# Near-history decays by a backward scan in place of key levels, and another engine for one weight split

### Which function is being tuned?

```python
def gla_chunk(S, q, k, g, v):          # g = log of the decays
    G = jnp.cumsum(g, axis=2)
    ...
    o = jnp.einsum('nhts,nhsv->nhtv', A, v) + jnp.einsum('nhtd,nhdv->nhtv', q * jnp.exp(G), S)
    G_last = G[:, :, -1:, :]
    S_new = jnp.exp(G_last[:, :, 0, :])[..., None] * S + jnp.einsum('nhsd,nhsv->nhdv', k * jnp.exp(G_last - G), v)
    return o, S_new
```

### What was edited?

Instead of raising the history's keys through seven levels, VectorE scans each head's 186 decays backward in place (a running product from the last position to the first), and GpSimd multiplies the keys by the shifted result once. The tree of sums is built for the core's own 256 positions alone. The flag is now read from the whole product (greater than zero) instead of from a sum of logs, its matmul stands before the second query unit instead of the third, and the total of the logs is computed only in the branch that needs it. The low half of the third gate unit (unit 14) is split by GpSimd instead of VectorE, behind the memsets and the small products, and that of unit 12 and 13 still by GpSimd, now behind the one product.

```diff
--- before.py
+++ after.py
@@ -35,7 +35,6 @@
 HEADS = 4
 D_FF = 2816
 EPS = 1e-6
-EXP_ZERO = -110.0
 Q_SCALE = float(P) ** -0.5
 WINDOWS = (2, 4, 8, 16)
 KD = D_MODEL // P
@@ -84,8 +83,9 @@
 
 LEVELS = 7
 HEADS_X = HEADS * XW
-TREE = tuple(2 * HEADS_X - (2 * HEADS_X >> l) for l in range(LEVELS))
-TREE_END = TREE[-1] + (HEADS_X >> LEVELS - 1)
+HEADS_OWN = HEADS * OWN
+TREE = (0,) + tuple(HEADS_X + HEADS_OWN - (2 * HEADS_OWN >> l) for l in range(1, LEVELS))
+TREE_END = TREE[-1] + (HEADS_OWN >> LEVELS - 1)
 C_IDENT = 0
 C_ONES = C_IDENT + P
 C_TRI = C_ONES + P
@@ -171,7 +171,7 @@
         with nc.sbuf_tensor("o_all", [P, 4 * HEADS, M], F32) as o_all:
             pass
         keys = sb("keys", [P, HEADS, XW])
-        tree = sb("tree", [P, TREE_END + 28])
+        tree = sb("tree", [P, 2 * HEADS_X])
         gate_decay = sb("gate_decay", [P, HEADS, XW])
         v_tok, v_small, v_hist = sb("v_tok", [P, 2, D_POOL]), sb("v_small", [P, D_POOL]), sb("v_hist", [P, 2, D_POOL])
         s_hist = sb("s_hist", [P, HEADS, P])
@@ -192,11 +192,13 @@
         var, rtmp = (tree[:, (5 + i) * XW:(6 + i) * XW] for i in range(2))
         lns = [[tree[:, HEADS_X + (2 * r + i) * XW:HEADS_X + (2 * r + i + 1) * XW] for i in range(2)] for r in range(2)]
 
-        def sums(l):
-            n = XW >> l
-            return tree[:, TREE[l]:TREE[l] + HEADS * n].rearrange("p (h n) -> p h n", h=HEADS)
-
-        log_f = sums(0)
+        log_f = tree[:, 0:HEADS_X].rearrange("p (h n) -> p h n", h=HEADS)
+
+        def own_sums(l):
+            if l == 0:
+                return log_f[:, :, HIST:]
+            return tree[:, TREE[l]:TREE[l] + (HEADS_OWN >> l)].rearrange("p (h n) -> p h n", h=HEADS)
+
         few0 = few[:, 0:24].rearrange("p (h n) -> p h n", h=HEADS)
         few1 = few[:, 24:36].rearrange("p (h n) -> p h n", h=HEADS)
         few2 = few[:, 36:40].rearrange("p (h n) -> p h n", h=HEADS)
@@ -338,7 +340,7 @@
                 return False
             if u < U_G or U_UP <= u < U_UP + 2:
                 return True
-            return u % 2 == 0 and u not in (U_G, U_UP + 2)
+            return u % 2 == 0 and u not in (U_G, U_G + 2, U_UP + 2)
 
         def low_count(u):
             return sum(low_on_dve(i) == low_on_dve(u) for i in range(u + 1))
@@ -377,7 +379,7 @@
 
 
         STAT_STEP = 1
-        FLAG_AT = 2
+        FLAG_AT = 1
         B_F, B_V, B_STAT, B_TOTAL = (0, 1, 2, 3), (4, 5, 6, 7), 7, 4
         B_Q, B_G = (0, 1, 2, 3), (4, 5, 6, 7)
         B_KHIST, B_SHIST, B_FEW = (2, 3), 2, 3
@@ -418,17 +420,13 @@
         def siblings(t, l):
             return [d.broadcast_to([P, HEADS, d.shape[2], 2 ** l]) for d in pairs(t)]
 
-        def own_sums(l):
-            return sums(l)[:, :, HIST >> l:]
-
-        def hist_sums(l):
-            return sums(l)[:, :, 0:HIST >> l]
-
         def own_decays(l):
             return own_sums(l) if l else gate_decay[:, :, HIST:]
 
-        def hist_decays(l):
-            return hist_sums(l) if l else gate_decay[:, :, 0:HIST]
+
+        def backward(t):
+            last = t[:, OLD - 1:OLD]
+            return bass.AP(last.tensor, last.offset, [list(last.ap[0]), [-1, OLD]])
 
         def take_branch(engine, name, zero):
 
@@ -1396,6 +1394,13 @@
                 own.settle()
                 v.scalar_tensor_tensor(out=u, in0=u, scalar=lb[:, 2, h:h + 1], in1=r, op0=ALU.mult, op1=ALU.mult).then_inc(k_ready, 1)
 
+            def hist_products(h):
+
+                dve.wait_ge(decay_ready, h + 1)
+                run = backward(gate_decay[:, h, :])
+                own.mark(v.tensor_tensor_scan(out=run, data0=run, data1=one.broadcast_to([P, OLD]), initial=1.0, op0=ALU.mult,
+                                              op1=ALU.mult))
+
             clamp(0)
             clamp(1)
             log_gate(0)
@@ -1409,31 +1414,27 @@
             log_gate(2)
             log_gate(3)
             key_gate(2)
+            hist_products(0)
+            hist_products(1)
             lo(9)
+            key_gate(3)
             dve.wait_ge(f_sum, HEADS)
-            old_small = log_f[:, :, OLD:HIST]
-            own.mark(v.tensor_copy(few0, old_small))
+            hist_products(2)
+            hist_products(3)
             own.settle()
-            dve.wait_ge(decay_ready, HEADS)
-            own.mark(v.memset(old_small, 0.0))
-            key_gate(3)
+            v.tensor_scalar(flag[:, :].unsqueeze(2), gate_decay[:, :, 0:1], 0.0, None, ALU.is_gt).then_inc(flag_ready, 1)
+            own.mark(v.tensor_copy(few0, log_f[:, :, OLD:HIST]))
             own.settle()
             for l in range(1, LEVELS):
                 if l > 1:
                     dve.wait_ge(tree_ready, l - 1)
-                left, right = pairs(sums(l - 1))
-                v.tensor_tensor(sums(l).unsqueeze(3), left, right, ALU.add).then_inc(tree_ready, 1)
+                left, right = pairs(own_sums(l - 1))
+                v.tensor_tensor(own_sums(l).unsqueeze(3), left, right, ALU.add).then_inc(tree_ready, 1)
             dve.wait_ge(tree_ready, LEVELS - 1)
             left, right = pairs(own_sums(LEVELS - 1))
             v.tensor_tensor(few7.unsqueeze(3), left, right, ALU.add).then_inc(tree_ready, 1)
-            last_sums = hist_sums(LEVELS - 1)
-            own.mark(v.tensor_tensor(total[:, :].unsqueeze(2), last_sums[:, :, 0:1], last_sums[:, :, 1:2], ALU.add))
-            own.settle()
-            own.mark(v.tensor_tensor(total[:, :].unsqueeze(2), total[:, :].unsqueeze(2), last_sums[:, :, 2:3], ALU.add))
-            own.settle()
             own.mark(v.tensor_tensor(few1.unsqueeze(3), few0.rearrange("p h (n t) -> p h n t", t=2)[:, :, :, 0:1],
                                      few0.rearrange("p h (n t) -> p h n t", t=2)[:, :, :, 1:2], ALU.add))
-            v.tensor_scalar(flag[:, :], total[:, :], EXP_ZERO, None, ALU.is_ge).then_inc(flag_ready, 1)
             own.settle()
             v.tensor_tensor(few2, few1[:, :, 0:1], few1[:, :, 1:2], ALU.add).then_inc(tree_ready, 1)
             dve.wait_ge(k_ready, HEADS)
@@ -1566,7 +1567,6 @@
             v.tensor_tensor(query_own, q_t[:, :, SMALL:M], own_decays(0), ALU.mult).then_inc(query_ready, 1)
             reach_keys(4)
             take_gate(0)
-            lo(14)
             reach_keys(5)
             take_gate(1)
             reach_keys(6)
@@ -1700,6 +1700,8 @@
                 rest_order.mark(v.tensor_tensor(nlb[:, :], hl1[:, :], hl1[:, :], ALU.subtract))
                 rest_order.settle()
                 v.tensor_scalar(nlb[:, :], nlb[:, :], -1.0, None, ALU.add).then_inc(nlb_ready, 1)
+                rest_order.mark(v.tensor_reduce(total[:, :], log_f[:, :, 0:OLD], mybir.AxisListType.X, ALU.add))
+                rest_order.settle()
                 for h in range(HEADS):
                     last = v.tensor_scalar(hacc[:, h * P:(h + 1) * P], ident, total[:, h:h + 1], None, ALU.mult)
                 last.then_inc(hist["acc"], 1)
@@ -1744,19 +1746,13 @@
             few_of = lambda t: t.rearrange("p h (n t) -> p h n t", t=2)
             (k_l, k_r), (k1_l, k1_r) = ((few_of(t)[:, :, :, 0:1], few_of(t)[:, :, :, 1:2]) for t in (k_few[:, :, :], k1_few))
             d0_l, d0_r = few_of(few0)[:, :, :, 0:1], few_of(few0)[:, :, :, 1:2]
-            own.mark(G.memset(keys[:, :, OLD:HIST], 0.0))
-            own.settle()
-            for l in range(LEVELS - 1):
-                pool.wait_ge(decay_ready, HEADS + min(l, 2))
-                left = blocks(keys[:, :, 0:HIST], l)[0]
-                own_step(G.tensor_tensor(left, left, siblings(hist_decays(l), l)[1], ALU.mult))
-                if l == 0:
-                    lo(12, 13)
-            last_decays = hist_sums(LEVELS - 1)
-            for stop, block_of in ((64, 1), (128, 2)):
-                left = keys[:, :, 0:stop]
-                G.tensor_tensor(left, left, last_decays[:, :, block_of:block_of + 1].broadcast_to([P, HEADS, stop]), ALU.mult).then_inc(hist_keys, 1)
-                pool.wait_ge(hist_keys, block_of)
+            G.memset(keys[:, :, OLD:HIST], 0.0).then_inc(hist_keys, 1)
+            pool.wait_ge(hist_keys, 1)
+            pool.wait_ge(flag_ready, 1)
+            old_keys = keys[:, :, 0:OLD - 1]
+            G.tensor_tensor(old_keys, old_keys, gate_decay[:, :, 1:OLD], ALU.mult).then_inc(hist_keys, 1)
+            lo(12, 13)
+            pool.wait_ge(w_lo_pool, low_count(U_G + 1))
 
             pool.wait_ge(hist_done, 1)
             G.memset(hist_tok[64:P, 1, :], 0.0).then_inc(rows_padded, 1)
@@ -1769,6 +1765,7 @@
             own.mark(G.tensor_tensor(kd[:, :, 0:2], k1_few[:, :, 0:2], few1[:, :, 1:2].broadcast_to([P, HEADS, 2]), ALU.mult))
             own.settle()
             G.tensor_copy(kd[:, :, 2:SMALL], k1_few[:, :, 2:SMALL]).then_inc(few_keys, 1)
+            lo(U_G + 2)
             pool.wait_ge(q_taken, HEADS)
             own_step(G.tensor_tensor(q0_few, q_t[:, :, 0:SMALL], few0, ALU.mult))
```

### Where does the old version spend its time?

One profiled execution on the slowest core, in us unless ns is written; L12 is line 12 of the kernel. 1 busy time (PEld: TensorE's weight loads), 2 busy tenths in 40 slices (PEclk: granted clock), 3 DMA queues, 4 the chain that ended last, 5 costly groups with the idle time before them and its releaser, 6 DMA issues.

```text
span 360.6 us, 6492 instructions; the slowest of 8 cores (357.3 to 360.6 us)
## 1 busy us (share of the span) xinstructions
PE 336.5 (93%) x2566; PEld 325.7 (90%) x2566; DVE 247.5 (69%) x357; ACT 190.2 (53%) x299; POOL 226.0 (63%) x217
## 2 busy tenths in 40 slices
PE   3999998958999999999999999999999999999980
PEld 2997888958999899999899999999999999999970
DVE  3797888982778867868798988988787764131204
ACT  3872896651732354774556556565465555444320
POOL 1002004997599537686899999999979776545402
PEclk9999999998999999999999999999999999999995
DMA  7983923721314017565545555555555565555103
GB/s 196 304 266 113 254 106 116 201 66 60 116 61 117 9 11 240 177 193 163 199 141 184 185 181 188 187 176 174 177 175 177 177 182 180 181 186 181 34 2 124
DMA packets 19231, 55.53 MB, mean 154 GB/s; under 512 B 3958, under 2 KB 5622, under 8 KB 19196
## 3 DMA queue, kind: packets, MB, share of 16 engines
q1 hardware_dynamic: 17312, 54.63, 48.0%
q10 hardware_dynamic: 1884, 0.43, 0.8%
HBM read 53.34 MB, written 1.70 MB: 153 GB/s over the span
## 4 chain that ended last, share of the span: by engine, by line
PE 74%; POOL 8%; issue 8%; DVE 6%; ACT 2%; DMA 1%; SPq 0%; DVEq 0%; POOLq 0%; ACTq 0%
PE ps L500 73%; POOL w_both L369 3%; POOL keys L1752 2%; DMA w_raw<-in_weights 1%; POOL keys L1758 1%; DVE conv L1664 1%; DVE x L1689 1%; POOL act_f L1852 1%; DVE w_both L369 1%; DVE tree L1231 1%; DVE rstd L1235 1%; ACT conv L1163 0%; DVE conv L1667 0%; POOL late L1773 0%; DVE wv_lo L369 0%
## 5 line engine op out<-in xcount | busy, mean ns | idle before, releaser
L500 PE MATMUL ps<-h_hi,w_both 128*128 128x262 f32 (+1 forms) x896 | 166.9, 287 | 3.0 <-DVE w_both L369 1.7
L500 PEld LDWEIGHTS ps<-h_hi,w_both 128*128 128x128 f32 x896 | 140.1, 191 | 3.6 <-issue 2.4
L369 POOL TENSOR_TENSOR w_both<-w_raw,w_both 128x1024 fp32r<-128x1024 f32 x43 | 107.1, 2494 | 53.5 <-DVE keys L1374 31.4
L500 PE MATMUL ps<-h_lo,w_both 128*128 128x262 f32 (+1 forms) x448 | 128.2, 286 | 0.0
L352 ACT CAST w_both<-w_raw 128x1024 fp32r<-128x1024 f32 x86 | 88.7, 1039 | 20.7 <-DMA w_raw<-in_weights 20.7
L500 PEld LDWEIGHTS ps<-h_lo,w_both 128*128 128x128 f32 x448 | 85.8, 191 | 0.0
L369 DVE TENSOR_TENSOR w_both<-w_raw,w_both 128x1024 fp32r<-128x1024 f32 x43 | 61.2, 1426 | 31.5 <-ACT w_both L352 31.4
L500 PE MATMUL ps<-act_hi,w_both 128*128 128x262 f32 x352 | 64.4, 284 | 0.0
L500 PEld LDWEIGHTS ps<-act_hi,w_both 128*128 128x128 f32 x352 | 54.6, 189 | 0.0
L500 PE MATMUL ps<-act_lo,w_both 128*128 128x262 f32 x176 | 50.0, 284 | 0.0
L1664 DVE SCALAR_TENSOR_TENSOR conv<-ext,vec,conv 128x262 f32<-128x262 f32 x22 | 29.4, 1334 | 17.9 <-ACT conv L1163 17.9
(11 more groups left out here) (213 smaller groups left out, 491.4 us busy)
## 6 DMA issues: line engine op xcount, KB each, us to landing
w_raw<-in_weights SPq DMA_DIRECT2D x92, 512.0 KB, 4.2
x<-in_x_win SPq DMA_DIRECT2D x1, 1048.0 KB, 12.7
w_raw<-in_weights SPq DMA_DIRECT2D x4, 256.0 KB, 6.2
x_raw<-in_x_win SPq DMA_DIRECT2D x4, 224.0 KB, 5.9
x_raw<-in_x_win SPq DMA_DIRECT2D x2, 448.0 KB, 9.7
out_y<-x SPq DMA_DIRECT2D x2, 393.0 KB, 3.3
tab<-in_tables SPq DMA_DIRECT2D x1, 288.0 KB, 12.3
out_y<-x SPq DMA_DIRECT2D x1, 262.0 KB, 4.1
```

The costliest lines, as they stand in the source:

```text
L369: v.tensor_tensor(unit_lo(u), unit_raw(u), unit_hi(u).bitcast(F32), ALU.subtract).then_inc(done, 1)
L500: return nc.tensor.matmul(out, lhs, rhs, start=first, stop=last)
```

### How fast was the old version?

| | us |
|---|---|
| median of 3 runs | 362.87 |
| lowest, highest | 362.68, 363.23 |
| the profiled execution | 362.56 |
| its span on the slowest core, core 6 | 360.6 |
| spans of all cores | 357.3 to 360.6 |
| TensorE busy, share of the span | 336.5, 93% |
| VectorE busy | 247.5, 69% |
| GpSimd busy | 226.0, 63% |
| ScalarE busy | 190.2, 53% |

### What happened to the run time?

Faster: a run takes 1.3% less time than it did.

The kernel after takes 358.69 us (median of 4 runs), the kernel before in the same runs 363.05 us. The ratio is 0.987, with a 95% interval of 0.984 to 0.990. A repetition of the same kernel gave 358.61 us beside 362.93 us, 0.989 (0.987 to 0.991). By the ratios the change is worth 4.0 to 4.8 us. One of the first four runs lay at 390.45 us, with one die at a lower clock throughout; the ratios leave it out, and the median of the three others is 358.27 us.

What follows compares the result with a forecast made beforehand. TensorE was taken as the bounding engine, its gaps setting the time. From 362.9 us, 4.3 us for earlier gate units and 1.0 us for the clock were subtracted, giving 357.6 us, range 355.8 to 360.4 us.

Steps and rivals of the forecast that it cites:

- The wait before the transposes: TensorE's 3.72 us idle before the history keys' transposes goes: one GpSimd product, estimated 3.7 us, makes keys final near 64 us.
- The third and fourth gate units: Their matmuls start near 75.3 instead of 78.30 us and near 80.9 instead of 85.22 us: 4.3 us gained.
- relief for VectorE: VectorE loses a split around the gate units; no size given. GpSimd takes the third unit's split, some 2.5 us.
- Scans, tree and flag: Scans 0.5 us each, tree saving 1.1 us, sums of totals 0.3 us, earlier flag stall: about 0.5 us net lost.
- The clock: Granted clock 0.87 over 13 us from 78 us costs 1.7 us; 1.0 us of it counted as gained.
- the wait ahead of the fourth gate unit: TensorE idles 1.32 us before the unit at 85.22 us, whose low half GpSimd splits late; start expected near 80.9 us.
- 4.3 + 1.0: Forecast gain: 4.3 us from earlier gate units, net of the 0.5 us loss, plus 1.0 us of the clock.

### Why was the prediction right, and where it was off?

**The main cause** of the 4.3 us is that TensorE no longer waits for GpSimd's seven-level product cascade before it transposes the history's keys. The time from the first scores to the transposes fell from 5.48 to 1.79 us on the mean of the eight cores, and with that idle stretch went the fall of TensorE's clock behind it, which had cost 2.0 us on that mean: 0.55 us in the transposes, 1.10 us in the third gate unit and 0.38 us in the fourth, each over its length at full clock. (On two of the eight cores the clock fell only in the fourth gate unit, behind a further wait of 1.3 us for GpSimd, which went too.) When an idle stretch of the same kind was put back alone, with the new arithmetic kept, the kernel took 361.6 us, 0.998 of the kernel before, and the clock fell again on five of eight cores.

**The wait before the transposes would vanish**, since one product would be done by 64 us. It was, at 61.25 us: the product over 740 elements took 2.23 us, not the 3.7 us that were scaled from a 384-element row. The row that was scaled has a strided, repeated operand, and VectorE's splits ran beside it in either kernel; that the operand makes the difference is likely and was not tested. The error had 12 us of slack to fall into.

**The third and fourth gate units would start near 75.3 and 80.9 us** on core 6. They started at 75.08 and 80.59 us. That close a hit is in part luck, as two errors cancelled. The keys were final nearly 3 us sooner than forecast, but GpSimd's memsets and small products behind the splits took 4.6 us, not 3 us, and its split of the third unit's weights 2.89 us, not 2.5 us. Four of the small products alone took 2.5 us (0.60, 1.19, 0.53 and 0.20 us) in place of 0.8 us before. So the third unit does wait 0.62 us for its weights.

**Moving the third gate unit's split was named as relief for VectorE**, without a price. It was no part of the gain: with the split back on VectorE, and the scan kept, the kernel took 356.6 us, 0.985 of before, against 0.987 and 0.989 with the move, and the third gate unit started 0.75 us sooner behind the transposes. Moved alone, without the scan, it made the kernel 366.2 us, slower by 3.3 us.

**Scans, tree and flag would cost about 0.5 us net.** The scans took 0.49 us each, as estimated (0.5 us); but the tree's row that the estimate names, 2.95 us for 1,764 outputs, gives 0.62 us at half speed, so the match is in part luck. The Trainium skill, "DVE: opcode table, instruction layouts, handler registers and perf-mode slots", section 6, "Datapath and trigger behaviour", says that the built-in scan runs at half throughput. The trace agrees roughly: an operation of 4 elements takes 0.17 us, and beyond that the scan takes 0.32 us for 186 elements and a plain two-input operation 0.45 us for 448, which is 1.7 against 1.0 ns for an element. The tree saved 0.77 us, not 1.1 us. The query stage, from the first query unit to the first scores, became 0.68 us longer on the mean (19.16 to 19.84 us). One core before had lost about 1.5 us in it to the clock; without that core the mean before is 18.78 us, so the new work costs nearer 1 us than 0.5 us. The early flag product costs nothing by itself: with it put later again that stage was 19.78 us instead of 19.84 us, because VectorE's split of the third query unit's weights sets that unit's start either way.

**The clock and the wait ahead of the fourth gate unit were the terms of the sum that were mis-sized.** The prediction took 1.7 us from core 6, by the granted clock of 0.87 over 13 us, and counted on 1.0 us of it; by the lengths of its stages that core lost 1.5 us. All of it came back, on every core: the granted clock over 70 to 92 us went from 0.84 or 0.92 to 1.00. On four other cores the loss before had been 2.4 to 2.7 us, so the mean is 2.0 us. The prediction also took 1.32 us of idle time ahead of the fourth gate unit from core 6; only two of the eight cores had it, since on the others TensorE came later, at 1.2 GHz, than the split. The mean over the cores is 0.34 us. The two errors have opposite signs, because a core that loses time to the clock has less left to wait. In all 4.3 + 1.0 = 5.3 us were forecast, and 4.7 us came in the stages between the first query unit and the first pooling-input unit (3.69 of the wait, 2.0 of the clock, 0.34 ahead of the fourth unit, less 0.68 in the query stage and about 0.7 us of new waiting for the split). Nothing was given back later: the part behind them is 268.60 us before and 268.56 us after. The time was 358.7 us, 1.1 us above the 357.6 us named.

### What carries over to other kernels?

An idle stretch of TensorE has two prices, its length and the clock behind it. Here an idle stretch of 3.7 us ahead of the transposes (on seven of eight cores in the kernel before) went with 2.0 us more through the clock on the mean, one of 3.3 us (put back alone) with 1.3 us, and one of 1.6 us (put back alone) with nothing; so the longest wait is the first to remove. The length alone does not decide. With 3.3 us the clock fell on five cores and stayed on three. In the query units it fell on a few cores behind much less: 1.4 and 0.9 us on one core of the kernel before, and 0.5 and 0.9 us on two cores of the kernel before with the split moved alone, while other cores with these same two short stretches kept it. What decides there was not found. Read a wait on all cores before it goes into a sum: what one core waits for, another has covered by its slower clock. The parts of a change are worth separate runs: here one of them lost 3.3 us alone and added nothing once the other was in.

### What did the runs show of the hardware that was not expected?

**Two-input operations of VectorE and GpSimd lengthen each other.** The split of 1,024 elements for unit 16 (the first of the pooling inputs) took 1.20 us on VectorE in the kernel before, with only small GpSimd operations beside it, and 3.29 us in the kernel after, where GpSimd had started a split of its own (2.37 us) just ahead of it. The VectorE timeline of core 6 in the kernel after:

```profile
76.79 3.29 DVE L371 TENSOR_TENSOR w_both<-w_raw,w_both 128x1024 fp32r<-128x1024 f32 x1
```

and its GpSimd at the same time:

```profile
76.63 2.37 POOL L371 TENSOR_TENSOR w_both<-w_raw,w_both 128x1024 fp32r<-128x1024 f32 x1
```

Likewise a copy of 12 elements on GpSimd took 1.19 us in the kernel after and 0.20 us in the kernel before. The Trainium skill, "SBUF — State Buffer", section "Who interferes with whom", says that a two-input operation of VectorE contends with a GpSimd instruction that reads SBUF, that the ports they share are an exclusive lock, and that the order of issue decides who blocks. The trace agrees: GpSimd's split ends at 79.00 us and VectorE's at 80.08 us, 1.08 us later, which is about the 1.20 us that the same split took in the kernel before. With the third gate unit's split back on VectorE the distance is the same: the unit 16 split starts at 78.60 us there, takes 1.61 us and ends at 80.21 us, 1.08 us behind GpSimd's split, which ends at 79.13 us.

**The FFN's first stage runs at one of two paces, core by core.** From its first matmul to the first of the down projection it took 128.3 us or 130.2 us on 62 of the 64 cores of the eight traces, with the same instructions. On the two cores below the granted clock was 1.00 from 180 to 277 us. Two cores of the kernel after, 0 and then 1, in the PE timeline:

```profile
199.98 0.40 PE L498 MATMUL ps<-h_hi,w_both 128*128 128x262 f32 x2
200.22 0.28 PE L498 MATMUL ps<-h_lo,w_both 128*128 128x262 f32 x1
200.34 0.40 PE L498 MATMUL ps<-h_hi,w_both 128*128 128x262 f32 x2
```

```profile
200.01 0.41 PE L498 MATMUL ps<-h_hi,w_both 128*128 128x262 f32 x2
200.26 0.28 PE L498 MATMUL ps<-h_lo,w_both 128*128 128x262 f32 x1
200.38 0.41 PE L498 MATMUL ps<-h_hi,w_both 128*128 128x262 f32 x2
```

Three matmuls take 0.36 us on the one core and 0.37 us on the other. The faster pace was seen on 2 of 8 cores before, on 3 and on 6 in the two traces of the kernel after, and on all 8 with the split back. What decides it was not found. By its size it can make single profiles of this kernel, and the slowest of eight cores, differ by up to 2 us where the stages above do not.
